# First token group of a hybrid trunk: weights used by halves, the last weights' products last, prompt scores by head pairs

## The diff under test

The order of group 0 is now v, u, ck, gate a, the weight preparation, queries, mixing, the next group's squares, the prompt's scores (which stood at the head of group 1), the next group's transposes, and gate b at the end. In v, u and ck of group 0 four banks are open together: the products of the first half of the rows of the weights go to all four, then those of the second half. Casts have a table of their own by engine (both halves of ga are VectorE's). Gate b's staging lies where ck's was, its load is issued last, behind all four sample tiles, and the small weights are issued behind ga. The prompt's scores go by head pairs: four 128-row products, then four 64-row products of the two heads in turn.

```diff
--- before.py
+++ after.py
@@ -25,22 +25,23 @@
 W_COLS = {"ck": (1536, 448), "v": (512, 512), "u": (0, 512), "ga": (1024, 512), "gb": (1984, 512)}
 W_ORDER = ("v", "u", "ck", "ga", "gb")
 
+CAST_V = (("v", 0), ("u", 0), ("ck", 0), ("ga", 0), ("ga", 1), ("gb", 0))
+CAST_A = (("v", 1), ("u", 1), ("ck", 1), ("gb", 1))
+
 
 
 def group_plan(g):
 
     nxt = g + 1 < NG
     if g == 0:
-        out = [("v", 0, t) for t in range(4)] + [("u", 0, h) for h in range(4)] + [("wprep",)]
-        out += [("ck", 0, t) for t in range(4)] + [("ckr", 0), ("vr", 0), ("xsq", 1, 0), ("xsq", 1, 1)]
-        out += [("ga", 0, 0), ("ga", 0, 1), ("ga", 0, 2), ("ctq", 0), ("ga", 0, 3), ("ctk", 0), ("xsq", 1, 2),
-                ("xsq", 1, 3), ("xrs", 1), ("qr", 0, 0), ("gb", 0, 0), ("q", 0, 0), ("gb", 0, 1), ("q", 0, 1),
-                ("gb", 0, 2), ("qr", 0, 1), ("gb", 0, 3), ("mix", 0, 0), ("q", 0, 2), ("trk", 1, 0), ("mix", 0, 1),
-                ("trk", 1, 1), ("q", 0, 3), ("mix", 0, 2), ("trk", 1, 2), ("mix", 0, 3), ("trk", 1, 3)]
+        out = [("v", 0, t) for t in range(4)] + [("u", 0, h) for h in range(4)] + [("ck", 0, t) for t in range(4)]
+        out += [("ckr", 0), ("vr", 0)] + [("ga", 0, h) for h in range(4)] + [("wprep",), ("ctq", 0), ("ctk", 0)]
+        out += [("q", 0, 0), ("q", 0, 1), ("qr", 0, 0), ("q", 0, 2), ("q", 0, 3), ("qr", 0, 1)]
+        out += [("mix", 0, t) for t in range(4)] + [("xsq", 1, t) for t in range(4)] + [("xrs", 1)]
+        out += [("ps", p, c, hh) for p in range(2) for c in range(2) for hh in range(2)]
+        out += [("trk", 1, q) for q in range(4)] + [("gb", 0, h) for h in range(4)]
         return out
     out = []
-    if g == 1:
-        out += [("ps", p, c, hh) for p in range(2) for c in range(2) for hh in range(2)]
     for t in range(4):
         out.append(("v", g, t))
         if g == 1 and t == 1:
@@ -274,7 +275,7 @@
                   QrU[:, :].bitcast(F32), aout[:, 0:4096].bitcast(F32), aout[:, 4096:8192].bitcast(F32),
                   sgb[:, 0:4096].bitcast(F32), sgb[:, 4096:8192].bitcast(F32)]
         win_st = {"v": (ada_st[0], ada_st[1]), "u": (ada_st[2], ada_st[3]), "ck": (ada_st[4], ada_st[5]),
-                  "ga": (ada_st[6], ada_st[7]), "gb": (ada_st[0], ada_st[1])}
+                  "ga": (ada_st[6], ada_st[7]), "gb": (ada_st[4], ada_st[5])}
         w_uqnT = ckvT[:, 0:1024]
         w_ukT = ckvT[:, 1024:1536]
         idf = rk[0]
@@ -387,6 +388,11 @@
         def blk(g):
             return 3 if g == 0 else g - 1
 
+        def cast_done(key, half):
+            if (key, half) in CAST_V:
+                return v_cast, CAST_V.index((key, half)) + 1
+            return a_cast, CAST_A.index((key, half)) + 1
+
         RX_N = {s: n + 1 for n, s in enumerate([s for s in PLAN_A if s[0] in ("xst", "xrs")])}
         ROPE_N = {}
         for _s in PLAN_A:
@@ -416,9 +422,26 @@
 
             def need_w(key, g):
                 if g == 0:
-                    i = W_ORDER.index(key)
-                    pe.wait_ge(v_cast, i + 1)
-                    pe.wait_ge(a_cast, i + 1)
+                    pe.wait_ge(*cast_done(key, 0))
+                    pe.wait_ge(*cast_done(key, 1))
+
+            def first_group(key, n):
+
+                bank = [open_f((key, 0, i)) for i in range(4)]
+                for half in range(2):
+                    pe.wait_ge(*cast_done(key, half))
+                    for i in range(4):
+                        for kc in range(4 * half, 4 * half + 4):
+                            w = w_in[key][:, kc * n:(kc + 1) * n]
+                            h = hT[0][:, kc * 512:(kc + 1) * 512]
+                            if key == "u":
+                                ins = pe.matmul(bank[i], lhsT=w[:, i * 128:(i + 1) * 128], rhs=h, start=(kc == 0),
+                                                stop=(kc == 7))
+                            else:
+                                ins = pe.matmul(bank[i][:, 0:n], lhsT=h[:, i * 128:(i + 1) * 128], rhs=w,
+                                                start=(kc == 0), stop=(kc == 7))
+                        if half == 1:
+                            ins.then_inc(F_full, 1)
 
             def feature_major(step, key):
                 _, g, h = step
@@ -486,9 +509,18 @@
                     if step[2] == 0:
                         for q in range(4):
                             pe.wait_ge(*tdone(("trk", g, q)))
-                    token_major(step, "v", 512)
+                    if g > 0:
+                        token_major(step, "v", 512)
+                    elif step[2] == 0:
+                        first_group("v", 512)
                 elif kind == "ck":
-                    token_major(step, "ck", 448)
+                    if step[1] > 0:
+                        token_major(step, "ck", 448)
+                    elif step[2] == 0:
+                        first_group("ck", 448)
+                elif kind == "u" and step[1] == 0:
+                    if step[2] == 0:
+                        first_group("u", 512)
                 elif kind in ("u", "ga", "gb"):
                     feature_major(step, kind)
                 elif kind == "ctq":
@@ -512,6 +544,9 @@
                 elif kind == "q":
                     _, g, h = step
                     bank = open_f(step)
+                    if g == 0 and h == 0:
+                        pe.wait_ge(*fdone(("wprep", 0)))
+                        pe.wait_ge(*fdone(("wprep", 1)))
                     pe.wait_ge(*tdone(("ctq", g)))
                     for k2 in range(2):
                         ins = pe.matmul(bank, lhsT=w_qp[:, k2 * 512 + h * 128:k2 * 512 + (h + 1) * 128],
@@ -544,25 +579,31 @@
                         ins = pe.matmul(bank[:, h * 128:(h + 1) * 128], lhsT=vn[t][:, h * 128:(h + 1) * 128],
                                         rhs=w_sT[:, h * 128:(h + 1) * 128], start=False, stop=(h == 3))
                     ins.then_inc(F_full, 1)
-                elif kind == "ps":
-                    _, p, c, hh = step
-                    bank = open_f(step)
+                elif kind == "ps" and step[3] == 0:
+
+                    _, p, c, _ = step
+                    bank = [open_f(("ps", p, c, hh)) for hh in range(2)]
                     if PS_N[step] == 0:
                         pe.wait_ge(*tdone(("ctk", 0)))
                         for h in range(4):
                             pe.wait_ge(*fdone(("q", 0, h)))
                         pe.wait_ge(*fdone(("qr", 0, 0)))
                         pe.wait_ge(*fdone(("qr", 0, 1)))
-                    h = 2 * p + hh
+                    for hh in range(2):
+                        for s in range(2):
+                            k0, q0 = tok0(0, 2 * s + c), 3 * 2048 + (2 * p + hh) * 512 + s * 256
+                            pe.matmul(bank[hh][:, s * 256:(s + 1) * 256], lhsT=ckvT[:, k0:k0 + 128],
+                                      rhs=QpT[:, q0:q0 + 256], start=(s == 0), stop=False,
+                                      skip_group_check=True)
                     for s in range(2):
-                        k0 = tok0(0, 2 * s + c)
-                        q0 = 3 * 2048 + h * 512 + s * 256
-                        r0 = 3 * 1024 + p * 512 + s * 256
-                        pe.matmul(bank[:, s * 256:(s + 1) * 256], lhsT=ckvT[:, k0:k0 + 128], rhs=QpT[:, q0:q0 + 256],
-                                  start=True, stop=False)
-                        ins = pe.matmul(bank[:, s * 256:(s + 1) * 256], lhsT=KrT[hh * 64:hh * 64 + 64, k0:k0 + 128],
-                                        rhs=QrU[hh * 64:hh * 64 + 64, r0:r0 + 256], start=False, stop=True)
-                    ins.then_inc(F_full, 1)
+                        k0, r0 = tok0(0, 2 * s + c), 3 * 1024 + p * 512 + s * 256
+                        for hh in range(2):
+                            ins = pe.matmul(bank[hh][:, s * 256:(s + 1) * 256],
+                                            lhsT=KrT[hh * 64:hh * 64 + 64, k0:k0 + 128],
+                                            rhs=QrU[hh * 64:hh * 64 + 64, r0:r0 + 256], start=False, stop=(s == 1),
+                                            skip_group_check=True)
+                            if s == 1:
+                                ins.then_inc(F_full, 1)
                 elif kind == "ppv":
                     _, p, hh = step
                     bank = open_f(step)
...
@@ -808,16 +846,16 @@
                     if 4 * g + h >= 2:
                         act.wait_ge(v_tg, 4 * g + h - 1)
                     act.activation(out=sga[h % 2][:, :], in_=fbank(step), func=AF.Silu).then_inc(fdone(step)[0], 1)
-                    if g == 0 and h == 1:
-                        cast("gb")
                 elif kind == "gb":
                     _, g, h = step
+                    if g == 0 and h == 0:
+                        cast("gb")
                     act.wait_ge(F_full, ffull(step))
                     if g == 0:
                         dst = p_sgb[:, h * 512:(h + 1) * 512]
```

(55 more changed lines are left out.)

## The computation

```python
h = _rmsnorm(x, norm_g) * (1 + scale) + shift
u, v, g_a, c_q, c_kv, k_rope, g_b = _split_in(h @ w_in)
a_out = _chunk_mlp(u, v, w_s, b_s, g_v) * jax.nn.silu(g_a)
q = (_rmsnorm(c_q, q_norm_g) @ w_uq).reshape(B, L, MLA_HEADS, QK_NOPE + QK_ROPE)
ckv = _rmsnorm(c_kv, kv_norm_g)
...
s = (qn @ kn.T + qr @ kr.T) * ATTN_SCALE;  p = softmax(s);  out = p @ v
...
y = concat([a_out, attn * jax.nn.silu(g_b)], -1) @ w_o
x = x + gate * y
```

## Where the time went without the edit

| | before |
|---|---|
| time, median of 3 runs | 647.69 us (647.38 to 648.33) |
| profiled execution, its own time | 649.25 us |
| its span on the slowest core | 647.6 us (cores 638.0 to 647.6) |
| PE busy | 557.5 us, 86% |
| DVE busy | 427.8 us, 66% |
| ACT busy | 379.4 us, 59% |
| POOL busy | 73.5 us, 11% |
| HBM read, written | 58.29 MB, 10.88 MB |

### Profiler output for the unedited kernel

The page is one execution under the profiler, slowest core; times in us unless marked ns, Lnnn a source line. Parts: engine busy times, 40 slices in busy tenths (PEclk is TensorE's granted clock), DMA queues, the critical chain, the costliest instruction groups (busy, mean ns, idle before and its releaser), DMA issues.

```text
span 647.6 us, 9761 instructions; the slowest of 8 cores (638.0 to 647.6 us)
## 1 busy us (share of the span) xinstructions
PE 557.5 (86%) x2780; PEld 227.4 (35%) x2780; DVE 427.8 (66%) x584; ACT 379.4 (59%) x590; POOL 73.5 (11%) x71
## 2 busy tenths in 40 slices
PE   0136969989999999998999988999999999999674
PEld 0122424434444445443233333233333333333221
DVE  2232466295475475365868999989888897979543
ACT  3114586775574774463646676676776777776412
POOL 1435300340140320500000000000000000000000
PEclk9999889799999999999899999999999999999768
DMA  8999933060130100046930241201111020201313
GB/s 232 331 309 308 296 105 131 1 155 1 17 131 1 18 0 2 2 63 105 204 117 32 95 166 67 99 33 66 66 65 66 6 97 30 99 32 68 129 66 130
DMA packets 19906, 63.76 MB, mean 98 GB/s; under 512 B 4496, under 2 KB 5392, under 8 KB 17808
## 3 DMA queue, kind: packets, MB, share of 16 engines
q1 hardware_dynamic: 15120, 57.11, 26.0%
q0 software_dynamic: 4736, 6.03, 6.6%
HBM read 58.29 MB, written 10.88 MB: 107 GB/s over the span
## 4 chain that ended last, share of the span: by engine, by line
PE 60%; DVE 11%; DMA 10%; issue 8%; ACT 5%; SPq 2%; POOL 2%; DVEq 0%; ACTq 0%; POOLq 0%
PE p_M L692 10%; PE p_O L641 9%; PE p_A L428 8%; PE p_A L617 8%; PE p_A L621 6%; DMA s_xin<-xs 5%; PE p_O L428 4%; DVE s_accD L1216 4%; DMA s_sgb<-w_ada 3%; PE p_M L665 2%; PE p_A L437 2%; POOL s_sga L1296 2%; SPq L1365 1%; ACT s_PT L879 1%; PE p_O L437 1%
## 5 line engine op out<-in xcount | busy, mean ns | idle before, releaser
L879 ACT ACTIVATE s_PT<-p_A 128x1024 bf16<-128x1024 f32 x160 | 163.6, 1023 | 89.0 <-PE p_A L621 63.7
L1216 DVE TENSOR_TENSOR s_accD<-s_accD,s_PT 128x1024 f32<-128x1024 f32 x152 | 185.8, 1222 | 19.7 <-ACT s_PT L879 10.2
L641 PE MATMUL p_O<-s_PT,s_ckv_tok 128*128 128x512 bf16 x320 | 96.2, 382 | 6.8 <-ACT s_PT L879 4.5
L617 PE MATMUL p_A<-s_QpT,s_ckvT 128*128 128x512 bf16 x320 | 96.3, 383 | 1.4 <-DVE s_aout L1176 1.2
L621 PE MATMUL p_A<-s_QrR,s_KrT 64*128 64x512 bf16 x256 | 50.4, 390 | 0.0
L1018 DVE TENSOR_REDUCE s_ss<-s_sga 128x4 f32<-128x512 f32 x20 | 13.6, 684 | 49.8 <-POOL s_sga L1296 49.8
L617 PEld LDWEIGHTS p_A<-s_QpT,s_ckvT 128*128 128x128 bf16 x320 | 31.0, 98 | 40.6 <-issue 4.3
L692 PE MATMUL p_M<-s_w_gate,s_aout 128*128 128x512 bf16 x128 | 35.6, 404 | 7.8 <-DVE s_sgb L1229 4.0
L641 PEld LDWEIGHTS p_O<-s_PT,s_ckv_tok 128*128 128x128 bf16 x320 | 25.0, 97 | 48.6 <-issue 32.6
L1261 DVE TENSOR_TENSOR s_yres<-p_M,s_xres 128x512 f32<-128x512 f32 x32 | 22.0, 689 | 24.8 <-PE p_M L692 17.9
L1296 POOL TENSOR_TENSOR s_sga<-s_vt 128x512 f32<-128x512 f32 x20 | 22.6, 1131 | 115.7 <-ACT s_vt L772 115.7
(11 more groups left out here) (243 smaller groups left out, 836.9 us busy)
## 6 DMA issues: line engine op xcount, KB each, us to landing
s_xres<-xs SPq DMA_DIRECT2D x16, 512.0 KB, 3.8
ys<-s_yres SPq DMA_DIRECT2D x16, 512.0 KB, 2.9
s_xin<-xs SPq DMA_DIRECT2D x8, 512.0 KB, 4.7
s_wo_st<-w_o SPq DMA_DIRECT2D x8, 512.0 KB, 3.8
s_xin<-xp SPq DMA_DIRECT2D x4, 512.0 KB, 9.0
s_QpT<-w_ada SPq DMA_DIRECT2D x2, 1024.0 KB, 11.7
s_aout<-w_ada SPq DMA_DIRECT2D x2, 1024.0 KB, 16.1
s_sgb<-w_ada SPq DMA_DIRECT2D x2, 1024.0 KB, 21.2
```

The costliest lines, as they stand in the source:

```text
L617: pe.matmul(ps[:, hh * 512:(hh + 1) * 512], lhsT=ckvT[:, k0:k0 + 128], rhs=QpT[:, q0:q0 + 512], start=True, stop=False)
L641: ins = pe.matmul(psO[:, hh * 512:(hh + 1) * 512], lhsT=ckv_tok[:, c * 128:(c + 1) * 128], rhs=PT[U % 4][:, hh * 512:(hh + 1) * 512], star ...
L879: act.activation(out=PT[U % 4][:, :], in_=psA[U % 2][:, :], func=AF.Exp).then_inc(a_exp, 1)
L1216: dve.tensor_tensor(out=ad[:, :], in0=ad[:, :], in1=PT[U % 4][:, :], op=ALU.add).then_inc(v_acc, 1)
```

## Measured

Change in run time: +0.56%.

| | before | after |
|---|---|---|
| time, median of 4 runs each in one session | 648.01 us (647.38 to 648.94) | 651.75 us (651.11 to 652.21) |
| ratio after to before | | 1.0056, 95% interval 1.0038 to 1.0073 |
| profiled execution, its own time | 649.25 us | 651.11 us |
| its span, slowest core | 647.6 us (core 3) | 649.6 us (core 0) |
| span, the other cores | 638.0 to 643.6 us | 641.3 to 647.5 us |

A forecast was written before the change was run, and what follows sets the result against it. DMA was taken to bound the kernel to about 85 us, then TensorE. Group 1 starting at about 111 us instead of 117.5 saves 6.5 us, less half a microsecond: 641.7 us, between 636.5 and 647.0.

The forecast's parts named there:

- 2 us for the weight preparation: Between gate a and group 1: 2 us allowed as a cost for the weight preparation moved behind gate a.
- the sum: Gate a's first product to group 1's: 37.9 us, about 28.5 us of it products at full pace, the rest idle.
- About 3 us of stall: Before gate b's last half: about 3 us of stall behind ScalarE's squares, exponentials, evictions and last cast.
- its way to the slower side: ScalarE's row delays gate b's second half 10 us, lower clock reaches group 1: 650 us; slower by over 0.2%: 0.08.
- The starting point: Group 1's first product in the kernel before, put at 117.49 us, from which the gain was reckoned.
- the forecast 111 us: Group 1's start in the changed kernel, put at about 111 us in place of 117.5.
- the 33.34 us of the last sample tile's load: Start of the kernel: ScalarE stands 33.34 us in the chain behind the last sample tile, landing after the last weights.
- The earlier weights: Small weights moved behind: first halves of the weights arrive about 3 us sooner and save one to two.
- Pairing the scores: Prompt's scores: pairing the 64-row products may save about 1.5 us, an estimate that they overlap.
- 6.8 less 1.5: Scores before group 1: 32 products at 0.214 us, 6.8 us, less about 1.5 us from pairing.
- Nearly all of a shift of group 1's start does reach the end: Behind group 1's start: later stages bound by TensorE, so nearly all 6.5 us reach the end, less half a microsecond.

The follow-up runs named there:

- the control: The changed kernel run again unaltered, beside the undo that also put v's gain back: 649.49 us, ratio 1.0051 to the kernel before.

## Review

### Why the prediction was wrong

**Main cause.** The kernel became slower (651.75 against 648.01 us, ratio 1.0056) because TensorE got two waits in series ahead of group 1, the first sample group. The first: GpSimd, which takes its instructions in order, was made to wait for gate b's first half (15.98 us on core 0) ahead of the two casts that the weight preparation needs, so that TensorE stood 5.3 to 8.5 us between gate a and the queries. The kernel before had a wait in that place too, 3.9 to 6.3 us for ScalarE's copy of the query latents, so this one costs only the difference: gate a came 3.3 us earlier, and the queries started no earlier, at 87.6 us in place of 87.8 us at the median core. The second is new: ScalarE's cast of gate b's second half stands behind its squares, exponentials and evictions, and TensorE stood 3.6 to 4.0 us for it. With GpSimd's table loads, and the wait ahead of them, put behind those casts alone the ratio was 1.0021 (1.0002 to 1.0041), with gate b's casts moved to VectorE alone 0.9997 (0.9975 to 1.0019), with both 0.9943 (0.9925 to 0.9962), against 1.0051 (1.0031 to 1.007) for the changed kernel run again, in a later session. Group 1 started at 114.0, 111.8, 109.2 and 116.3 us in these, at the median core of one profile each, and the costs about add (2.2 and 4.5 us alone, 7.1 us together). Both edits only change the order and the engine of small work; they turn the loss into a gain.

**"2 us for the weight preparation" was the step that failed first.** For idle time that the change brings in on the way from gate a to group 1, the sum had 5 us: 3 at gate b's second half and 2 for the weight preparation moved behind gate a. On core 0 TensorE was idle 16.79 us in that stretch: 8.30 ahead of the preparation, 0.79 for the copy of the query latents, 1.94 inside the scores, 1.06, 0.40 and 0.28 at the transposes, 3.97 at gate b. The preparation was priced by the durations of its operations, and not by what stands ahead of them in each engine's list. The diff showed the new wait on GpSimd in the step ahead of the preparation. And even without it, VectorE's scalings come behind its work on gate a: 5.2 to 7.0 us of idle time stayed with GpSimd's order mended. With the preparation put back ahead of ck, 4.13 us stayed in the same place for ScalarE's copy of the query latents, idle time that the sum did not keep. The Trainium skill, page "PSUM — Partial Sum Buffer", section "Engine vs sequencer instructions", says that the queues of ScalarE, VectorE and GpSimd are strictly first in, first out. The trace agrees: GpSimd's cast started at 83.83 us, right behind the table loads that had waited for gate b until 82.2 us; with only GpSimd's order mended, the products that need the cast started at 74.5 to 78.0 us.

**"About 3 us of stall" at gate b's second half was right as a stall (3.59 to 3.97 us), and wrong as its price.** Behind the stall the granted clock was low, so the products that followed were slow too. Windows of the changed kernel, core 0 (length, PE, PEld, DVE, ACT, POOL busy with counts, granted clock, DMA share, GB/s):

```profile
106.00:110.00 4.00, 0.03 (x2) 0.14 (x2) 0.25 (x1) 3.24 (x3) 0.00 (x0) 0.82 0.00 0
110.00:114.00 4.00, 4.00 (x10) 1.47 (x10) 0.00 (x0) 0.73 (x1) 0.00 (x0) 0.50 0.82 261
```

After 4 us without work TensorE ran at 0.50 of its clock, 1.2 GHz, over the first 4 us of gate b: 10 products, where the pace of 5.34 us for 24 that other cores reached gives 18. With the cast moved, gate b's first 24 products took 6.45 us on the slowest core in place of 8.17 us on the slowest core of the control, and group 1 came 4.5 us earlier at the median core: 3.4 us because gate b started earlier, the rest because it ran faster. The Trainium skill, page "TensorE: Matmul & The Clock Gate", section "What's actually happening", says that the throttled state is the default and activity releases it; the trace agrees as far as the clock was low behind the stall and came back while gate b ran. But the stall is not the only cause. With the cast moved, three of the eight cores ran gate b at full pace (5.34 us for 24 products) and five did not; the slowest of them was at 0.50 from 104 to 108 us with no wait for the cast, behind transposes with short gaps. The prediction named this row of work and the lower clock as its way to the slower side, but took them for unlikely, with a delay of 10 us; that this way ended at 650 us, near the measured time, is partly luck, since part of the loss had another cause.

**The starting point was one late core.** The forecast took group 1's start from 117.5 to 111 us. But 117.5 us was the slowest core's; the median core started at 111.4 us and the earliest at 109.3 us. The trace of the slowest core alone made waiting for weights look larger than it is on the others: its u products started at 63.4 us, those of the others at 57.7 to 59.7 us. With both waits gone the median core starts group 1 at 109.2 us, only 2.2 us earlier than in the kernel before, and the latest at 109.9 us. That is ahead of the forecast 111 us, and yet the gain is 0.57% where 0.92% was forecast. The cores' spans of all executions tell how often one falls behind: in 16 of the kernel before, the slowest core was 0.8 to 6.4 us behind the median one (3.2 in the middle), and in 4 with both waits mended 1.3 to 1.8 us. The median core gained 2.9 us of span there and the slowest 4.2 us, so about a third of that gain is a narrower spread. In the changed kernel run again the median core lost 4.5 us. A core 5.5 us behind the median, as in the profile that the forecast was made from, is rare: 2 of the 23 executions of the kernel before in the two later sessions had one.

**The sample tiles were not what held the start up.** The prediction read the 33.34 us of the last sample tile's load, in the chain of the kernel before, as time in which ScalarE stood. It is the time that the load was under way: on that core ScalarE did casts and evictions in that stretch, waited mostly for TensorE and for weights, and waited 0.88 us for the tile. So by its timeline little was to be had from an earlier landing; no run moved the tiles alone.

**The earlier weights came as early as was said; their worth is not shown.** The first halves were to come 3 us sooner and save one to two us, and gate a starts 3.3 us earlier at the median core. How much of this reaches the end no run isolates. With the preparation, the small weights and v's gain put back, the kernel had a ratio of 1.0097 against 1.0051, and group 1 started at 118.8 us in place of 116.3, but not only for later weights: TensorE then waited 4.4 to 6.6 us for GpSimd's casts ahead of ck.

**Pairing the scores did overlap, and saved more of TensorE's time than was said.** In the changed kernel the 64-row products of the two heads start at the same time, two by two, and the 128-row ones, no longer in turn with them, came 0.11 us apart in place of 0.21. All 32 products take 3.6 us at full clock on core 0 where the sum had 6.8 less 1.5. But most of the saving went into waits: 1.94 us inside the scores for ScalarE's exponentials, which stand behind its four squares and a table load of 1.28 us, and 1.06 us behind them for VectorE's normed tiles, which wait for the same squares. No run took the pairing back alone, so its share of the time is not shown.

**Nearly all of a shift of group 1's start does reach the end.** This held: on the slowest core of the two profiles the span ended 530.1 and 530.3 us after that start, and at the median core the start came 5.7 us later and the end 4.6 us. Only the shift had the other sign.

### What to carry to other kernels

When a step moves in a common plan, go through each engine's own list and ask what now stands in front of its part, waits for loads above all; the cost of a small cast is the queue ahead of it, not its microsecond. Put the last cast before a long run of products on an engine that idles there. And read the timeline of several cores before an absolute time goes into a sum: the slowest core's trace can hold a delay that no other core has.

### What the runs showed that was not expected

- Two 64-row products in different row halves, to different banks, ran at once: in the changed kernel's timeline of PE both heads' products start at 95.82 us and the next pair at 95.94 us, while in the kernel before each such product took 0.21 us, and so did each 128-row one between them, at full clock. In the changed kernel two 128-row ones in a row are 0.11 us apart. Four 128-row products take 0.54 us there in place of 0.86, and four 64-row ones 0.32 in place of 0.86. So part of the saving is that products of 128 and 64 rows no longer alternate; why alternating them cost time, these runs do not show. The Trainium skill, page "TensorEngine Tiling (Array Packing)", section "Theoretical Speedup", gives up to twofold for a contraction of 64 rows or fewer; the trace agrees for these pairs (0.12 us for two, where one of 128 rows takes 0.11). The first three lines are of the kernel before, core 0, the others of the changed one, core 0.

```profile
104.92 0.27 PE L561 MATMUL p_A<-s_QpT,s_ckvT 128*128 128x256 bf16 x1
105.12 0.28 PE L563 MATMUL p_A<-s_QrU,s_KrT 64*128 64x256 bf16 x1
105.33 0.28 PE L561 MATMUL p_A<-s_QpT,s_ckvT 128*128 128x256 bf16 x1
...
95.28 0.38 PE L595 MATMUL p_O<-s_QpT,s_ckvT 128*128 128x256 bf16 x2
95.50 0.38 PE L595 MATMUL p_A<-s_QpT,s_ckvT 128*128 128x256 bf16 x2
95.82 0.28 PE L601 MATMUL p_O<-s_QrU,s_KrT 64*128 64x256 bf16 x1
95.82 0.28 PE L601 MATMUL p_A<-s_QrU,s_KrT 64*128 64x256 bf16 x1
95.94 0.27 PE L601 MATMUL p_O<-s_QrU,s_KrT 64*128 64x256 bf16 x1
95.94 0.27 PE L601 MATMUL p_A<-s_QrU,s_KrT 64*128 64x256 bf16 x1
```

- The cores of one execution differ by much more than repeated times do: in one profile of the kernel before, group 1's start spread over 8.2 us between cores, where four executions lay within 1.6 us; with both waits mended it spread over 1.3 us.
- A load that seems harmless, the gain of v spread over 128 partitions (256 KB), kept GpSimd waiting 2.49 us (core 7), and with it everything behind it on that engine, when the small weights were put back ahead of it and it stayed behind u. In the first profile of the changed kernel, where it is behind u as well, no core shows that wait.
